# Gathering the rows of two expert tiles with one indirect DMA into 128 partitions

## The chip, the cores and the metric

The kernel runs on one core of a Trainium2 chip. The metric is the device time of one execution in microseconds (us), the median of several runs; lower is better.

## The reference, cut to what matters

One inference step of a hybrid decoder layer: two parallel head groups (a chunked state-space scan and a diagonal complex one), an output projection, then a mixture of experts over 520 tokens that are kept (512 prompt tokens and 8 sample tokens), then a norm. The change lies in the mixture of experts:

```python
def _hier_moe(x, rc_w, rc_b, rf_w, rf_b, w_gate, w_up, w_down):
    # coarse top-1 group of 4, then top-2 of the 8 experts in it; SwiGLU experts
    ...
    gates = p_sel * jnp.einsum('tk,tke->te', vals, jax.nn.one_hot(eid, MOE_EXPERTS, dtype=jnp.float32))
    out = jnp.zeros_like(t)
    for e in range(MOE_EXPERTS):               # 32 experts, d_model 1024, d_ff 512, float32
        h = jax.nn.silu(t @ w_gate[e]) * (t @ w_up[e])
        out = out + gates[:, e:e + 1] * (h @ w_down[e])
```

Each token goes to 2 of 32 experts, so 1040 rows of 1024 float32 (4 KB) are worked on. The weights of one expert are three matrices of 2 MB.

## The kernel before, in words

The head groups and the projection fill the first half of the program. Their result, 520 rows, is stored to `x_scr` in device memory. The router then sorts the 1040 row uses into *tiles*: T = 64 slots of one expert, at least one tile for each expert, in the experts' order. The routing of these inputs gives 34 tiles with 1 to 64 rows each; tiles 0 to 3 have 32, 49, 63 and 56. A slot without a row holds the token number 4096 (`ABSENT`), which is out of bounds for the gather and is skipped.

The index tables are made on TensorE out of one-hot matrices (L1056 to L1076, into PSUM banks 5 to 7) and evacuated: `tok_of` [64, 56] holds in column q the token of each slot of tile q (L2036), `dst_of` where the results go, `gate_of` and `root_of` the factors.

Then a loop over tiles runs on four engines at once. The order on each engine is the order of the code; semaphores tie them together.

- TensorE (`expert`, L1084): for each tile 16 gate matmuls (L1093), 16 up matmuls (L1102), 8 transposes of the next tile's rows (`x_transposes`, L1065), 2 transposes (L1109) and 8 down matmuls (L1118). A float32 matmul shows as two instructions in the profile, so one tile has 32 instructions of L1093. It loops exactly over the tiles there are.
- ScalarE (L1461): silu (L1467), staging of the next tile's gathered rows, scaled (L1472, waits for the semaphore `gath` of that tile), half of the result's eviction (L1476).
- VectorE (L2051): product of the two halves (L2058), two evictions (L2062, L2064), the other half of the result (L2072, L2075). `yadd` tells that a tile's result is complete.
- GpSimd (L677): for each tile the scatter of its result to `out_scr` (L662, waits for `yadd`), then an index copy (L687) and the gather of the tile four further on (L657) into `xg[u]`, whose four buffers are two pairs of partition halves: u = 0 and 2 in partitions 0 to 63, u = 1 and 3 in 64 to 127, u // 2 choosing the columns of `kxf`.

ScalarE, VectorE and GpSimd unroll four tiles (RING = 4) and loop over the tiles rounded up to a multiple of four; the turns past the last tile work on slots that are all absent.

SyncE issues the weight loads in the experts' order (`load_gate_up` L540, `load_down` L553): 4 buffers each for gate and up weights, 3 for down weights. The first ones are loaded ahead of the loop; the load of expert e waits until the tiles of expert e - 4 (or e - 3 for down) are through their matmuls. At the end SyncE waits for the scatters, loads `out_scr` back in five pieces (L578), VectorE adds the two rows of each token (L2082), ScalarE squares and sums (L1484, L1486), VectorE scales (L2094) and SyncE stores.

Of the kernel before, what the change touches and what calls it, by code (L numbers as in the profile page):

```python
# [28 lines left out]
I32 = mybir.dt.int32  # L29
ACT = mybir.ActivationFunctionType  # L30
ALU = mybir.AluOpType
AX = mybir.AxisListType

P = 128
D = 1024
# [9 lines left out]
NT = N - META  # L45
# [20 lines left out]
T = 64  # L66
MAXT = E + (2 * NT) // (T + 1)
IDXC = 56
TURN = 19
RING = 4  # L70
# [11 lines left out]
ABSENT = 4096.0  # L82
# [5 lines left out]
def build(nc, a):  # L88
    ctx = ExitStack()
    with ctx:  # L90
        def sb(name, shape, dt=F32):
            return ctx.enter_context(nc.sbuf_tensor("sb_" + name, shape, dt))

        def sem(name):
            return ctx.enter_context(nc.semaphore(name))
# [145 lines left out]
            "p (a t) -> p a t", t=IDXC) for i in range(2))  # L241
        side = [slice(0, T), slice(T, 2 * T)]
        xg = [kxf[side[u % 2], 2 * D * (u // 2):2 * D * (u // 2) + D] for u in range(RING)]
        yo = [kxf[side[u], D:2 * D] for u in range(2)]
        s5b = sb("s5b", [P, 14 * G5])
        Aj = s5b[:, 0:4 * G5].rearrange("p (o a g) -> p o a g", o=2, a=2)
# [15 lines left out]
        xds = sb("xds", [P, 8, NS])  # L262
        ysm = sb("ysm", [P, NS, 8])
        ssum = sb("ssum", [P, 5])
        tok_of = sb("tok_of", [T, IDXC], I32)
        gate_of = sb("gate_of", [P, IDXC])
        idc = [sb(f"idc{i}", [T, 1], I32)[:] for i in range(RING)]
        rwc = [sb(f"rwc{i}", [T, 1], I32)[:] for i in range(2)]
        cum = sb("cum", [1, E + 1], I32)
        gate = sb("gate", [P, 2, 5])  # L270
# [59 lines left out]
        wg_ld = [sem(f"wg_ld{i}") for i in range(GBUF)]  # L330
        wu_ld = [sem(f"wu_ld{i}") for i in range(GBUF)]
        wd_ld = [sem(f"wd_ld{i}") for i in range(DBUF)]
        gath = [sem(f"gath{i}") for i in range(RING)]
        idc_done, staged, xtr, xev, gmm, umm, silu, hr, htr, hev, dmm, yev = (sem(x) for x in (
            "idc_done", "staged", "xtr", "xev", "gmm", "umm", "silu", "hr", "htr", "hev", "dmm", "yev"))
        rwc_done, yadd, yo_free = sem("rwc_done"), sem("yadd"), sem("yo_free")
# [253 lines left out]
        def _(pl):  # L590
# [61 lines left out]
                    pl.wait_ge(h0s_st[b % 2], 16 * (b // 2))  # L652
                pl.dma_start(hout[b], h0b[b]).then_inc(h0s_st[b % 2], 16)

            def gather(u, index):

                nc.gpsimd.indirect_dma_start(xg[u], None, x_scr, bass.IndirectOffsetOnAxis(ap=index, axis=0),  # L657
                                             bounds_check=NT - 1, oob_is_err=False).then_inc(gath[u], 16)

            def scatter(u, rows_, index):  # L660

# [3 lines left out]
            pl.wait_ge(tab_ev, 1)  # L665
            pl.wait_ge(xs_st, 16 * 13)
            pl.wait_ge(x1t_mm, 10)
            gather(1, tok_of[:, 1:2])
            gather(0, tok_of[:, 0:1])
            pl.wait_ge(tab_mm, 5)  # L670
            gather(2, tok_of[:, 2:3])
            gather(3, tok_of[:, 3:4])
            pl.wait_ge(dst_done, 1)
            pl.wait_ge(gath[0], 16)
            scatter(1, xg[0], dst_of[:, IDXC - 1:IDXC])
# [1 line left out]
            with pl.Fori(0, (nt + RING - 1) // RING) as it:  # L677
                for u in range(RING):
                    nc.gpsimd.tensor_copy(rwc[u % 2], dst_of[:, bass.ds(it * RING + u, 1)]).then_inc(rwc_done, 1)
                    pl.wait_ge(rwc_done, it * RING + u + 1)  # L680
                    pl.wait_ge(yadd, it * RING + u + 2)
                    pl.nop(nofuse=True)
                    scatter(u % 2, yo[u % 2], rwc[u % 2])
                    pl.wait_ge(yst[(u + 1) % 2], (it * 2 + (u + 1) // 2) * 16 + 16 * ((u + 1) % 2))
                    pl.nop(nofuse=True)
                    pl.sem_inc(yo_free, 1)
                    nc.gpsimd.tensor_copy(idc[u], tok_of[:, bass.ds(it * RING + u + RING, 1)]).then_inc(idc_done, 1)  # L687
                    pl.wait_ge(idc_done, it * RING + u + 1)
                    pl.nop(nofuse=True)
                    gather(u, idc[u])  # L690

            for u in range(RING):
                pl.wait_ge(gath[u], ((nt + RING - 1) // RING) * 16 + 16)
            for u in range(2):
                pl.wait_ge(yst[u], ((nt + RING - 1) // RING) * 32 + 16 * u)
            pl.nop(nofuse=True)
# [3 lines left out]
        def _(pe):  # L700
# [353 lines left out]

            pe.wait_ge(oh_done, 1)
            for j in range(10):  # L1056
                last = mm(ps[0:T, 6, 256:256 + IDXC], oh_row[:, j, :], oh_tok[:, j, :], start=j == 0, stop=j == 9)
            last.then_inc(tab_mm, 1)
            for j in range(1, 10, 2):
                last = mm(ps[0:T, 7, 0:IDXC], oh_row[:, j, :], oh_tok[:, j, :], start=j == 1, stop=j == 9)  # L1060
# [72 lines left out]
        def _(ac):  # L1133
# [327 lines left out]
            with ac.Fori(0, (nt + RING - 1) // RING) as it:  # L1461
                for u in range(RING):
                    q = it * RING + u
                    ac.wait_ge(silu, q + 1)
                    ac.wait_ge(gmm, q + 1)
                    ac.wait_ge(hr, q + 1)
                    act_(sg, ps[:, 0, 0:256], ACT.Silu).then_inc(silu, 1)  # L1467

                    ac.wait_ge(staged, q + 1)
                    ac.wait_ge(xtr, q + 2)  # L1470
                    ac.wait_ge(gath[(u + 1) % RING], it * 16 + 16 + 16 * ((u + 1) // RING))
                    act_(xst, xg[(u + 1) % RING], ACT.Copy, scale=root_of[:, bass.ds(q + 1, 1)]).then_inc(staged, 1)  # L1472
                    ac.wait_ge(dmm, q + 2)
                    ac.wait_ge(yo_free, q + 1)
                    far, cols = side[1 - u % 2], slice(512 * (1 - u % 2), 512 * (1 - u % 2) + 512)
                    act_(yo[u % 2][:, cols], ps[far, 4, :], ACT.Copy, scale=gate_of[far, bass.ds(q, 1)]).then_inc(yev, 1)  # L1476
                ac.nop(nofuse=True)
# [13 lines left out]
        def _(dv):  # L1491
# [541 lines left out]
            dv.wait_ge(x1t_mm, 10)  # L2033
            V.tensor_copy(first[:, 512:1024], ps[64:128, 4, :]).then_inc(x1t_ev, 1)
            dv.wait_ge(tab_mm, 2)
            V.tensor_scalar(tok_of[:], ps[0:T, 6, 256:256 + IDXC], -1.0, ABSENT, ALU.mult, ALU.add).then_inc(tab_ev, 1)  # L2036
            dv.wait_ge(tab_mm, 3)
            ts(dst_f, ps[0:T, 7, 0:IDXC], 1.0, 2.0 * ABSENT, ALU.min, ALU.add)
            stt(dst_f, ps[0:T, 6, 256:256 + IDXC], -2.0, dst_f, ALU.mult, ALU.add)
# [11 lines left out]
            with dv.Fori(0, (nt + RING - 1) // RING) as it:  # L2051
                for u in range(RING):
                    q = it * RING + u
                    dv.wait_ge(yadd, q + 1)
                    dv.wait_ge(silu, q + 2)
                    dv.wait_ge(umm, q + 1)
                    dv.wait_ge(htr, q + 1)
                    V.tensor_tensor(hh.rearrange("p (j c) -> p c j", j=2), sg.rearrange("p (c j) -> p c j", j=2),  # L2058
                                    ps[:, 1, 0:256].rearrange("p (c j) -> p c j", j=2), ALU.mult).then_inc(hr, 1)
                    dv.wait_ge(htr, q + 2)  # L2060
                    dv.wait_ge(dmm, q + 1)
                    V.tensor_copy(ht.rearrange("p a b -> p (a b)"), ps[:, 3, 0:256]).then_inc(hev, 1)  # L2062
                    dv.wait_ge(xtr, q + 3)
                    V.tensor_tensor(xt, ps[:, 2, :].rearrange("p (k t) -> p k t", k=KD), bc(g8, 2, T), ALU.mult).then_inc(xev, 1)  # L2064

                    near, cols = side[u % 2], slice(512 * (u % 2), 512 * (u % 2) + 512)
                    others = slice(512 * (1 - u % 2), 512 * (1 - u % 2) + 512)
                    dv.wait_ge(staged, q + 1)
                    dv.wait_ge(gath[u], it * 16 + 16)
                    dv.wait_ge(yo_free, q + 1)  # L2070
                    dv.wait_ge(dmm, q + 2)
                    V.scalar_tensor_tensor(yo[u % 2][:, cols], ps[near, 4, :], gate_of[near, bass.ds(q, 1)], xg[u][:, cols],  # L2072
                                           ALU.mult, ALU.add)
                    dv.wait_ge(yev, q + 1)
                    V.tensor_tensor(yo[u % 2][:, others], yo[u % 2][:, others], xg[u][:, others], ALU.add).then_inc(yadd, 1)  # L2075
# [103 lines left out]
```

## Time and profile before

| | us |
|---|---|
| three runs, median (lowest to highest) | 1036.95 (1036.17 to 1039.53) |
| the profiled execution | 1035.65 |
| its span from the first to the last instruction | 1033.8 |
| TensorE busy | 938.7 (91%) |
| VectorE busy | 490.0 (47%) |
| ScalarE busy | 306.0 (30%) |
| GpSimd busy | 252.7 (24%) |
| share of the 16 DMA engines that the queue of SyncE's loads took | 67.9% |
| share that GpSimd's queue took | 6.1% |

The loop over tiles lies between about 533 and 1009 us. A busy share is an average over stages, so it doesn't say what sets the end; the rows further down are taken stage by stage. L and a number is a line of the kernel before. "<-" behind a time in brackets names what ended an engine's idle time.

### The profile page before, as it was taken

The page shows a single profiled execution, that of the slowest core. Times are in us where ns is not written, and L with a number is a line of the kernel's source. Part 1 is how long each engine was busy: PE and PEld are TensorE (multiplying, and loading weights), DVE is VectorE, ACT ScalarE, POOL GpSimd, SP SyncE. Part 2 cuts the span into 40 slices and gives each one's busy share as a digit, 9 for nine tenths or more (in the row PEclk, how much of TensorE's full clock was granted, in tenths as well). Part 3 has the DMA queues.
Part 4 walks back from the last instruction along what each step waited for, and adds up shares of the span by engine and source line. Part 5 has one row for each costly group of instructions (what it writes and reads, how often), then busy time and mean ns, then how long its engine had stood idle before and what let it go on. Part 6 is the DMA issues. An engine that isn't in the chain of part 4 may idle for free.

```text
span 1033.8 us, 16845 instructions
## 1 busy us (share of the span) xinstructions
PE 938.7 (91%) x6364; PEld 679.0 (66%) x6364; DVE 490.0 (47%) x843; ACT 306.0 (30%) x634; POOL 252.7 (24%) x511
## 2 busy tenths in 40 slices
PE   8999999999999999999989999999987787887880
PEld 7889779877787788998765555555554444444440
DVE  6999877344557779864452222222221111211217
ACT  3025323453314776223311212121211102111125
POOL 0100788888520011000011111111211101111113
PEclk9999999999999999999999999999999999999995
DMA  7685163121079748457499999999999999999976
GB/s 282 123 144 94 26 121 91 42 64 43 32 162 195 259 148 289 138 212 303 175 364 394 411 402 393 385 406 396 398 397 404 399 408 408 415 414 416 420 311 249
DMA packets 87845, 277.32 MB, mean 268 GB/s; under 512 B 37392, under 2 KB 56720, under 8 KB 70488
## 3 DMA queue, kind: packets, MB, share of 16 engines
q1 hardware_dynamic: 77520, 253.96, 67.9%
q0 software_dynamic: 8800, 19.60, 6.1%
q10 hardware_dynamic: 1456, 2.79, 0.8%
q8 instruction: 50, 0.82, 0.3%
q14 instruction: 19, 0.16, 0.1%
HBM read 262.17 MB, written 23.55 MB: 276 GB/s over the span
## 4 chain that ended last, share of the span: by engine, by line
PE 68%; DMA 21%; SPq 5%; DVE 3%; issue 1%; ACT 1%; ACTq 0%; POOLq 0%; DVEq 0%
PE ps L720 24%; DMA sb_arena<-w_up 17%; PE ps L987 9%; PE ps L1118 8%; PE ps L1102 7%; PE ps L1093 7%; PE ps L1065 2%; SPq L451 2%; DMA y_scr<-sb_arena 2%; SPq L545 2%; PE ps L752 1%; PE ps L811 1%; DVE sb_arena L2062 1%; PE ps L868 1%; PE ps L842 1%
## 5 line engine op out<-in xcount | busy, mean ns | idle before, releaser
L720 PE MATMUL ps<-sb_arena 128*128 128x260 f32 (+2 forms) x1152 | 264.9, 391 | 5.0 <-ACT sb_arena L1321 2.7
L720 PEld LDWEIGHTS ps<-sb_arena 128*128 128x128 f32 x1152 | 219.6, 192 | 50.3 <-issue 6.7
L1118 PE MATMUL ps<-sb_arena 128*64 128x512 f32 x544 | 129.3, 618 | 22.7 <-DVE sb_arena L2062 20.2
L1093 PE MATMUL ps<-sb_arena 128*64 128x256 f32 x1088 | 124.0, 380 | 17.4 <-issue 17.4
L1102 PE MATMUL ps<-sb_arena 128*64 128x256 f32 x1088 | 124.0, 380 | 16.2 <-DMA sb_arena<-w_up 16.2
L2058 DVE TENSOR_TENSOR sb_s5b<-sb_s5b,ps 128x256 f32<-128x256 f32 x36 | 22.4, 623 | 229.9 <-PE ps L1102 229.3
L1093 PEld LDWEIGHTS ps<-sb_arena 128*64 128x64 f32 x1088 | 84.2, 137 | 67.2 <-issue 39.2
L662 POOL DMA_INDIRECT out_scr<-sb_kxf,sb_rwc x36 | 33.1, 918 | 366.8 <-DVE sb_kxf L2075 357.6
L1102 PEld LDWEIGHTS ps<-sb_arena 128*64 128x64 f32 x1088 | 78.3, 137 | 58.4 <-DMA sb_arena<-w_up 22.6
L1476 ACT ACTIVATE sb_kxf<-ps,sb_gate_of 64x512 f32<-64x512 f32 x36 | 24.6, 682 | 274.5 <-PE ps L1118 273.2
L1118 PEld LDWEIGHTS ps<-sb_arena 128*64 128x64 f32 x544 | 38.8, 141 | 91.3 <-issue 63.4
L2072 DVE SCALAR_TENSOR_TENSOR sb_kxf<-ps,sb_gate_of,sb_kxf 64x512 f32<-64x512 f32 x36 | 27.0, 750 | 125.1 <-PE ps L1118 124.5
L1502 DVE TENSOR_TENSOR sb_arena<-sb_arena 128x64 f32<-128x64 f32 (+13 forms) x87 | 78.0, 896 | 15.8 <-DMA sb_arena<-ssm_in 10.3
L987 PE MATMUL ps<-sb_y_hi,sb_wo_hi 128*128 128x260 f32 x256 | 52.7, 287 | 1.0 <-issue 1.0
L987 PE MATMUL ps<-sb_y_lo,sb_wo_hi 128*128 128x260 f32 x256 | 51.5, 283 | 0.0
L987 PE MATMUL ps<-sb_y_hi,sb_wo_lo 128*128 128x260 f32 x256 | 51.4, 282 | 0.0
L657 POOL DMA_INDIRECT sb_kxf<-x_scr,sb_idc x36 | 35.8, 994 | 30.8 <-POOL sb_idc L687 27.3
L987 PEld LDWEIGHTS ps<-sb_y_hi,sb_wo_hi 128*128 128x128 f32 x256 | 39.5, 188 | 4.4 <-issue 4.3
L1065 PEld LDWEIGHTS ps<-sb_cst,sb_arena 64*128 64x128 f32 x280 | 33.5, 199 | 13.1 <-issue 13.1
L1472 ACT ACTIVATE sb_arena<-sb_kxf,sb_arena 64x1024 f32<-64x1024 f32 x36 | 41.3, 1147 | 0.9
L987 PEld LDWEIGHTS ps<-sb_y_lo,sb_wo_hi 128*128 128x128 f32 x256 | 39.5, 188 | 0.0
L987 PEld LDWEIGHTS ps<-sb_y_hi,sb_wo_lo 128*128 128x128 f32 x256 | 39.4, 188 | 0.0
(319 smaller groups left out, 1194.1 us busy)
## 6 DMA issues: line engine op xcount, KB each, us to landing
sb_arena<-w_gate SPq DMA_DIRECT2D x32, 2048.0 KB, 34.7
sb_arena<-w_up SPq DMA_DIRECT2D x31, 2048.0 KB, 35.5
sb_arena<-w_down SPq DMA_DIRECT2D x31, 2048.0 KB
sb_arena<-wi SPq DMA_DIRECT2D x27, 512.0 KB, 4.3
sb_arena<-w_out SPq DMA_DIRECT2D x16, 512.0 KB, 4.2
sb_arena<-ssm_in POOLq DMA_DIRECT2D x8, 512.0 KB, 9.5
sb_arena<-wglu SPq DMA_DIRECT2D x8, 512.0 KB, 5.2
o_ssm_s<-sb_arena POOLq DMA_DIRECT2D x8, 512.0 KB, 3.9
```

Source lines behind the costliest of these rows:

```text
L657: nc.gpsimd.indirect_dma_start(xg[u], None, x_scr, bass.IndirectOffsetOnAxis(ap=index, axis=0), bounds_check=NT - 1, oob_is_err=False).the ...
L662: nc.gpsimd.indirect_dma_start(out_scr, bass.IndirectOffsetOnAxis(ap=index, axis=0), rows_, None, bounds_check=2 * NT - 1, oob_is_err=Fals ...
L720: last = mm(ps[:, b0 + h, 0:t1 - t0], ring[w % 3][:, k, :], src[:, k, t0:t1], start=k == 0, stop=k == KD - 1)
L987: last = mm(ps[:, 2 * (o % 2) + h, 0:HALF], w_[:, k, :], y_[:, k, HALVES_T[h][0]:HALVES_T[h][1]], start=k == 0 and j == 0, stop=k == KD - ...
L1065: last = nc.tensor.transpose(ps[:, 2, k * T:(k + 1) * T], rows_[:, k::KD], cst[0:T, C_ID:C_ID + T])
L1093: last = mm(ps[64 * r:64 * r + 64, 0, 0:256], xt[:, k, :], Wg[i][:, k, 256 * r:256 * r + 256], start=k == 0, stop=k == KD - 1)
L1102: last = mm(ps[64 * r:64 * r + 64, 1, 0:256], xt[:, k, :], Wu[i][:, k, 256 * r:256 * r + 256], start=k == 0, stop=k == KD - 1)
L1118: last = mm(ps[64 * r:64 * r + 64, 4, :], ht[:, k % 2, 64 * (k // 2):64 * (k // 2) + 64], Wd[j][:, k, 512 * r:512 * r + 512], start=k == 0 ...
L1472: act_(xst, xg[(u + 1) % RING], ACT.Copy, scale=root_of[:, bass.ds(q + 1, 1)]).then_inc(staged, 1)
L1476: act_(yo[u % 2][:, cols], ps[far, 4, :], ACT.Copy, scale=gate_of[far, bass.ds(q, 1)]).then_inc(yev, 1)
L1502: link(V.tensor_tensor(o, x, y, op))
L2072: V.scalar_tensor_tensor(yo[u % 2][:, cols], ps[near, 4, :], gate_of[near, bass.ds(q, 1)], xg[u][:, cols], ALU.mult, ALU.add)
```

## The change

Tiles 2v and 2v + 1 of a group of four are fetched by one gather into all 128 partitions of one buffer, `xg_pair[v]`, with an index of 128 rows; the buffers themselves lie where they lay. The table `tok_of` becomes [128, 28]: its partitions 0 to 63 hold the even tiles, 64 to 127 the odd ones. For that, ten matmuls write the odd tiles' tokens to PSUM partitions 64 to 127, between the ten that write all tiles' tokens, and VectorE evacuates two pieces. The semaphores `gath` are two instead of four.

```diff
-        tok_of = sb("tok_of", [T, IDXC], I32)
+        tok_of = sb("tok_of", [P, IDXC // 2], I32)
-        idc = [sb(f"idc{i}", [T, 1], I32)[:] for i in range(RING)]
+        idc = [sb(f"idc{i}", [P, 1], I32)[:] for i in range(2)]
...
-            gather(1, tok_of[:, 1:2])
             gather(0, tok_of[:, 0:1])
             pl.wait_ge(tab_mm, 5)
-            gather(2, tok_of[:, 2:3])
-            gather(3, tok_of[:, 3:4])
+            gather(1, tok_of[:, 1:2])
...
                     pl.sem_inc(yo_free, 1)
-                    nc.gpsimd.tensor_copy(idc[u], tok_of[:, bass.ds(it * RING + u + RING, 1)]).then_inc(idc_done, 1)
-                    pl.wait_ge(idc_done, it * RING + u + 1)
-                    pl.nop(nofuse=True)
-                    gather(u, idc[u])
+                    if u % 2 == 1:
+                        v = u // 2
+                        nc.gpsimd.tensor_copy(idc[v], tok_of[:, bass.ds(it * 2 + v + 2, 1)]).then_inc(idc_done, 1)
+                        pl.wait_ge(idc_done, it * 2 + v + 1)
+                        pl.nop(nofuse=True)
+                        gather(v, idc[v])
...
             for j in range(10):
-                last = mm(ps[0:T, 6, 256:256 + IDXC], oh_row[:, j, :], oh_tok[:, j, :], start=j == 0, stop=j == 9)
+                mm(ps[0:T, 6, 256:256 + IDXC], oh_row[:, j, :], oh_tok[:, j, :], start=j == 0, stop=j == 9)
+                last = mm(ps[T:2 * T, 6, 256:256 + IDXC // 2], oh_row[:, j, :], oh_tok[:, j, 1::2],
+                          start=j == 0, stop=j == 9)
             last.then_inc(tab_mm, 1)
...
-                    ac.wait_ge(gath[(u + 1) % RING], it * 16 + 16 + 16 * ((u + 1) // RING))
+                    ac.wait_ge(gath[(u + 1) % RING // 2], it * 16 + 16 + 16 * ((u + 1) // RING))
...
-            V.tensor_scalar(tok_of[:], ps[0:T, 6, 256:256 + IDXC], -1.0, ABSENT, ALU.mult, ALU.add).then_inc(tab_ev, 1)
+            V.tensor_scalar(tok_of[0:T], ps[0:T, 6, 256:256 + IDXC:2], -1.0, ABSENT, ALU.mult, ALU.add)
+            V.tensor_scalar(tok_of[T:2 * T], ps[T:2 * T, 6, 256:256 + IDXC // 2], -1.0, ABSENT,
+                            ALU.mult, ALU.add).then_inc(tab_ev, 1)
...
-                    dv.wait_ge(gath[u], it * 16 + 16)
+                    dv.wait_ge(gath[u // 2], it * 16 + 16)
```

On TensorE, between the router and the gate matmuls of tile 0 (L1057 makes the token table, L1060 a mask, L1065 transposes tile 0's rows, L1072 and L1075 the factor tables), there stand before:

```order
L1051 MATMUL ps<-sb_kxf,sb_arena 64x512 x2
L1057 MATMUL ps<-sb_kxf 64x56 x10
L1060 MATMUL ps<-sb_kxf 64x56 x5
L1065 MATMUL ps<-sb_cst,sb_arena 128x64 x8
L1072 MATMUL ps<-sb_kxf 64x56 x10
L1075 MATMUL ps<-sb_s5b,sb_kxf 64x56 x10
```

and now, from the last of ten pairs of table matmuls on (line numbers of the changed kernel):

```order
L1058 MATMUL ps<-sb_kxf 64x56
L1059 MATMUL ps<-sb_kxf 64x28
L1063 MATMUL ps<-sb_kxf 64x56 x5
L1068 MATMUL ps<-sb_cst,sb_arena 128x64 x8
L1075 MATMUL ps<-sb_kxf 64x56 x10
L1078 MATMUL ps<-sb_s5b,sb_kxf 64x56 x10
```

Ten matmuls are added ahead of everything that follows on TensorE; nothing else moves there.

On GpSimd, in the loop, from the end of the scatter of u = 0 to the end of u = 1 (`rwc` and `idc` are the copied index columns, `yst` counts landed scatters), there stand before:

```order
L687 ISA [waits yst1]
L687 COPY sb_idc0<-sb_tok_of 64x1
L657 DMA sb_kxf<-x_scr,sb_idc0 64x1024 [waits idc_done]
L679 ISA
L679 COPY sb_rwc1<-sb_arena 64x1
L681 REGISTER_ALU [waits rwc_done]
L662 DMA out_scr<-sb_kxf,sb_rwc1 1040x1024 [waits yadd]
L684 ISA
L687 ISA [waits yst0]
L687 COPY sb_idc1<-sb_tok_of 64x1
L657 DMA sb_kxf<-x_scr,sb_idc1 64x1024 [waits idc_done]
```

and now:

```order
L678 ISA [waits yst1]
L678 COPY sb_rwc1<-sb_arena 64x1
L680 REGISTER_ALU [waits rwc_done]
L663 DMA out_scr<-sb_kxf,sb_rwc1 1040x1024 [waits yadd]
L683 ISA
L688 ISA [waits yst0]
L688 COPY sb_idc0<-sb_tok_of 128x1
L658 DMA sb_kxf<-x_scr,sb_idc0 128x1024 [waits idc_done]
```

The gather of the even tile has moved behind the scatter of the odd one; that of the odd tile stands where it stood, and fetches both.

On ScalarE, in the turn u = 3, where the first tile of the next four is staged, nothing moves (before is shown):

```order
L1467 ACTIVATE sb_s5b<-ps 128x256 [waits hr,gmm,silu]
L1470 REGISTER_ALU [waits staged]
L1471 REGISTER_ALU [waits xtr]
L1472 ISA [waits gath0]
L1472 ACTIVATE sb_arena<-sb_kxf,sb_arena 64x1024
L1476 ISA [waits yo_free,dmm]
L1476 ACTIVATE sb_kxf<-ps,sb_gate_of 64x512
```

What `gath0` stands for has changed: the gather of tile 4k + 4 alone before, that of tiles 4k + 4 and 4k + 5 now.

## Rows read from the trace of the kernel before

**Rows 1.** Windows: us, busy PE PEld DVE ACT POOL, clock, DMA share, GB/s.

```profile
540.00:745.00 205.00, 196.20 (x1471) 111.34 (x1469) 49.59 (x83) 40.76 (x53) 37.60 (x66) 1.00 1.01 398
745.00:1000.00 255.00, 208.04 (x1496) 119.81 (x1492) 49.30 (x82) 42.73 (x55) 38.70 (x68) 0.98 1.01 409
950.00:1000.00 50.00, 40.57 (x305) 23.91 (x303) 8.97 (x15) 9.44 (x12) 8.27 (x16) 1.00 1.00 415
```

**Rows 2.** DMA issues, windows 560:600 and 951:952: count, KB, median us to landing.

```profile
sb_arena<-w_gate SPq DMA_DIRECT2D x3, 2048.0 KB, 20.9
...
sb_arena<-w_gate SPq DMA_DIRECT2D x1, 2048.0 KB, 43.5
```

**Rows 3.** Chain that ended last, in order of time: start us, us, what.

```profile
942.18 41.08 DMA sb_arena<-w_up
...
994.70 3.67 PE ps L1093 x32
```

**Rows 4.** Timeline of the start: start us, us, engine, line, instruction.

```profile
528.35 1.37 PE L1057 MATMUL ps<-sb_kxf 128*64 128x56 f32 x20
...
529.76 0.21 DVE L2036 TENSOR_SCALAR sb_tok_of<-ps 64x56 int32<-64x56 f32 x1 [0.30 <-PE ps L1057]
...
530.86 1.00 POOL L657 DMA_INDIRECT sb_kxf<-x_scr,sb_tok_of  x1 [137.16 <-DVE sb_tok_of L2036]
...
534.57 0.93 POOL L657 DMA_INDIRECT sb_kxf<-x_scr,sb_tok_of  x1 [1.44 <-PE ps L1075]
...
537.34 0.33 SPq L545 DMA_DIRECT2D sb_arena<-w_gate  x1
```

**Rows 5.** Windows of 2 us at the start, columns as in rows 1.

```profile
536.00:538.00 2.00, 2.00 (x22) 1.91 (x20) 0.00 (x0) 0.62 (x1) 0.72 (x1) 1.00 0.90 211
538.00:540.00 2.00, 2.00 (x22) 1.91 (x20) 0.00 (x0) 1.96 (x3) 0.00 (x0) 1.00 1.08 303
```

**Rows 6.** DMA issues of the four first gathers: median us to landing.

```profile
sb_kxf<-x_scr,sb_tok_of POOLq DMA_INDIRECT x4, 5.7
```

**Rows 7.** Timeline of two stretches of the loop.

```profile
550.71 0.97 POOL L657 DMA_INDIRECT sb_kxf<-x_scr,sb_idc  x1 [0.84 <-POOL sb_idc L687]
...
562.72 1.15 ACT L1472 ACTIVATE sb_arena<-sb_kxf,sb_arena 64x1024 f32<-64x1024 f32 x1
...
565.60 1.09 PE L1065 MATMUL ps<-sb_cst,sb_arena 64*128 64x64 f32 x8
...
920.55 0.96 POOL L657 DMA_INDIRECT sb_kxf<-x_scr,sb_idc  x1 [0.85 <-POOL sb_idc L687]
...
936.78 1.15 ACT L1472 ACTIVATE sb_arena<-sb_kxf,sb_arena 64x1024 f32<-64x1024 f32 x1
```

**Rows 8.** Line 657 alone, window 545:1000, its transfers.

```profile
DMA to landing us min/median/max: 7.4/9.0/11.3
```

**Rows 9.** Part 5 of the page: count of the gate matmul's instructions, busy, mean ns.

```profile
L1093 PE MATMUL ps<-sb_arena 128*64 128x256 f32 x1088 | 124.0, 380 | 17.4 <-issue 17.4
```

**Rows 10.** Timeline behind the last matmul, GpSimd, ScalarE, VectorE.

```profile
1011.80 1.40 POOL L657 DMA_INDIRECT sb_kxf<-x_scr,sb_idc  x1 [0.85 <-POOL sb_idc L687]
...
1011.88 1.15 ACT L1472 ACTIVATE sb_arena<-sb_kxf,sb_arena 64x1024 f32<-64x1024 f32 x1
1014.30 0.68 ACT L1476 ACTIVATE sb_kxf<-ps,sb_gate_of 64x512 f32<-64x512 f32 x1 [1.27 <-POOLq L685]
...
1015.11 0.69 DVE L2075 TENSOR_TENSOR sb_kxf<-sb_kxf 64x512 f32<-64x512 f32 x1
1015.83 1.21 DVE L2082 TENSOR_TENSOR sb_arena<-sb_arena 8x1024 f32<-8x1024 f32 x1
...
1020.22 1.23 DVE L2082 TENSOR_TENSOR sb_arena<-sb_arena 128x1024 f32<-128x1024 f32 x1 [1.14 <-DMA sb_arena<-out_scr]
```

**Rows 11.** DMA issues, window 1018:1034, transfers without a valid row: us to landing.

```profile
out_scr<-sb_kxf,sb_rwc POOLq DMA_INDIRECT x1, 5.4
sb_kxf<-x_scr,sb_idc POOLq DMA_INDIRECT x1, 3.4
```

More of the change, by code:

```diff
@@ L243, in build @@
         xg = [kxf[side[u % 2], 2 * D * (u // 2):2 * D * (u // 2) + D] for u in range(RING)]
+        xg_pair = [kxf[:, 2 * D * v:2 * D * v + D] for v in range(2)]
         yo = [kxf[side[u], D:2 * D] for u in range(2)]
@@ L332, in build @@
         wd_ld = [sem(f"wd_ld{i}") for i in range(DBUF)]
-        gath = [sem(f"gath{i}") for i in range(RING)]
+        gath = [sem(f"gath{i}") for i in range(2)]
         idc_done, staged, xtr, xev, gmm, umm, silu, hr, htr, hev, dmm, yev = (sem(x) for x in (
@@ L653, in _, with gather @@
                 pl.dma_start(hout[b], h0b[b]).then_inc(h0s_st[b % 2], 16)
-            def gather(u, index):
-                nc.gpsimd.indirect_dma_start(xg[u], None, x_scr, bass.IndirectOffsetOnAxis(ap=index, axis=0),
-                                             bounds_check=NT - 1, oob_is_err=False).then_inc(gath[u], 16)
+            def gather(v, index):
+                nc.gpsimd.indirect_dma_start(xg_pair[v], None, x_scr, bass.IndirectOffsetOnAxis(ap=index, axis=0),
+                                             bounds_check=NT - 1, oob_is_err=False).then_inc(gath[v], 16)
             def scatter(u, rows_, index):
@@ L686, in _ @@
                     pl.sem_inc(yo_free, 1)
-                    nc.gpsimd.tensor_copy(idc[u], tok_of[:, bass.ds(it * RING + u + RING, 1)]).then_inc(idc_done, 1)
-                    pl.wait_ge(idc_done, it * RING + u + 1)
-                    pl.nop(nofuse=True)
-                    gather(u, idc[u])
-            for u in range(RING):
-                pl.wait_ge(gath[u], ((nt + RING - 1) // RING) * 16 + 16)
+                    if u % 2 == 1:
[4 more added lines that the diff above has]
+                        gather(v, idc[v])
+            for v in range(2):
+                pl.wait_ge(gath[v], ((nt + RING - 1) // RING) * 16 + 16)
             for u in range(2):
```

## The prediction

> **What bounds the kernel now.** Three views were read, in this order: the windows by stage, the chain of waits with the landing times of the weight loads, then the timeline around each place that the change touches. The windows [rows 1] tell the reader which resource is never free: from 540 to 1000 us the 16 DMA engines are booked at a share of 1.01 and move 398 to 415 GB/s, while TensorE is busy 196 of 205 us in the first half and 208 of 255 in the second. Up to 745 both look full. Which of them sets the end is read from the landings [rows 2]: a 2 MB gate load takes 20.9 us from issue to landing around 580 us and 43.5 us at 951 us, although 2 MB at 400 GB/s are 5 us. So loads queue ever deeper, TensorE frees buffers faster than they are filled, and from 745 us on it waits for weights: the chain has a w_up load that takes 41.08 us, to 983.3 [rows 3]. The last gate load, issued just after 951 and 43.5 us under way, lands at about 994.6; the last gate matmuls start at 994.70 [rows 2, 3]. The stream of expert weights, from its start at about 537 us to its end, is the clock of this kernel; what TensorE, ScalarE or GpSimd lose in between is paid from the queue. Two stretches are not covered by it: the start, where the queue is empty, and the tail behind the last matmul.
>
> **The start: matmuls for the wider index table.** Ten matmuls of 64x28 are added beside the ten of 64x56. The profile shows a matmul of this type as two instructions: 20 in 1.37 us, 68 ns each [rows 4]. Twenty more cost 1.37 us at the same price; at half the price, for half the columns, 0.7. TensorE is packed from there to the gate matmuls of tile 0, and SyncE issues the fifth gate load at 537.34 when these end [rows 4]. That load restarts the weight stream, whose earlier loads are then drained: from 536 to 538 us the DMA engines moved 211 GB/s, and 303 in the next 2 us [rows 5], with the four first gathers in flight. So nothing hides the delay: the stream starts at about 538.7. I take **+1.3 us**, bounds 0.7 and 1.4. The second evacuation of the table on VectorE (0.21 us, [rows 4]) delays only the first gather.
>
> **The start: where the first gathers fall.** Before, the first of four gathers starts at 530.86 and the third, tile 2's, at 534.57; their median from issue to landing is 5.7 us [rows 4, 6], so most of their rows are served in the gap ahead of the restarted stream, where they cost nothing. After, the first pair can start at 530.86 + 1.3 + 0.2 = 532.4, and the second, behind the later table, at 534.57 + 1.3 = 535.9, to land at 541.6 or later. The routing of these inputs gives 32, 49, 63 and 56 rows for tiles 0 to 3. The 119 rows of the second pair then run beside the weight stream instead of ahead of it: 119 x 4 KB = 0.49 MB, at 400 GB/s 1.2 us; some of it overlapped before too. I take **+1.0 us**, bounds 0 and 2 (a first pair that also comes too late). The sum of the start is +2.3 us, bounds 0.7 and 3.4. If tile 1 is staged some microseconds late because its rows now come with tile 0's, the weight loads already issued cover that.
>
> **The loop.** Of 40 gathers 20 go, 17 of them beside the weight stream, and 18 of 36 index copies; GpSimd is idle most of the time and nobody waits for it in the loop, so that is worth nothing. What matters is that an even tile's gather is issued one tile later: for tile 4k+4 behind the scatter of tile 4k+1, not 4k. In the stretch where TensorE is full, a gather issued at 550.71 would be wanted by the staging of 562.72: 12.0 us, and 1.7 more until the transposes at 565.60 (staging takes 1.15), so 13.7 [rows 7]. In the later stretch it is 920.55 to 936.78, 16.2 us. A 64-row gather lands in 7.4, 9.0 or 11.3 us (minimum, median, maximum) [rows 8]. For 128 rows the lower bound is that of 64 and the upper is twice it, 14.8 to 22.6; I take 12, the median plus one more descriptor build (0.97, [rows 7]) and about 2 us for twice the rows per engine, nearest to the 11.3 row. That gives stalls of 0 to 2 us on TensorE in the first stretch, covered by the 15 us of queued loads (20.9 less one load's own 5), and none in the second. **0 us**; the upper end is a rival below. The bytes are the same, and so is the stream's length.
>
> **The tail.** There are 34 tiles (1088 gate matmul instructions [rows 9], 32 a tile), but the loops of ScalarE, VectorE and GpSimd go in fours: 36 turns. In the last turn (q = 35) ScalarE stages a tile 36 that isn't there, and first waits for its gather. Before, that gather was issued after tile 32 and had landed long ago: staging ran at once and began at 1011.88 [rows 10]. After, it belongs to the pair issued behind the scatter of tile 33, where a gather stands at 1011.80 [rows 10]. Behind its landing now come, one after the other: staging 1.15, the ScalarE eviction 0.68, the VectorE add 0.69, two sums of fetched rows at 1.21 each, with gaps about 5.0 us; only then the third sum, which began at 1020.22 when its load had landed and from which the closing chain runs [rows 10]. So the delay is 1011.80 + landing + 5.0 - 1020.22 = landing - 3.4. The trace has two indirect transfers without a valid row in this stretch: a gather that lands in 3.4 us, a scatter in 5.4 [rows 11]. The out_scr loads are in flight just then, so I go by the scatter, plus 1.0 for building 128 descriptors: 6.4, a delay of **+3.0 us**. Bounds: 3.4 gives 0; the fastest gather under full load plus one build, 8.4, gives 5.0.
>
> **The sum.** The profiled execution took 1035.65 us, 1033.8 of it span. 1035.65 + 2.3 + 0 + 3.0 = 1040.95. The median of the runs is 1036.95, 1.3 above that execution, so the forecast for the median is **1042.2 us**, slower by 0.5%. A measurement of this kernel can tell about 0.3%, 3.1 us, from no change.
>
> **Rivals.** (1) Only one of the two terms is paid: the last gather lands in 3.4 us and the tail costs nothing, or the start is absorbed. For it: the 3.4 row, and that the start's second term is a matter of 2 us of overlap. Against: out_scr loads are in flight at 1012 us. Time: 1036.95 + 2.3 or + 3.0, so 1039.2 to 1040.0, within 0.3%. (2) Not slower, because each indirect transfer has a price on the full DMA engines and 17 go away. From 540 to 745 us, with many rows, the engines move 398 GB/s; from 950 to 1000, with few, 415 [rows 1]. If the whole difference, 4.1% of 205 us = 8.4 us, were the price of the some 33 indirect transfers there, each costs 0.25 us, and 17 fewer give 4.3 back: 1037.9, no change. It decides from 5.3/17 = 0.31 us each. Against it: the rows themselves are small packets and explain the difference as well. A page of the Trainium skill would have it larger: "DMA: Bandwidth & Descriptors", section "Anatomy of one DMA — SWDGE (gpsimd) path", puts a fixed 2.0 us on each such DMA. By that figure 17 fewer would be an estimated 34 us, 1008 us in all; but the page lays it to completion latency, and the DMA share of 1.01 [rows 1] leaves no idle time for it to fill. (3) The gather of 128 rows becomes the bound: at the upper 22.6 us it misses the later stretch's 16.2 + 3 by 3.4 us in each of some 8 pairs, 27 us: 1069. It decides from about 19 us, and no gather here took over 11.3.
>
> **How the numbers follow.** Both terms paid: 0.64. Rival 1: 0.21. Rival 2: 0.11, of which 0.05 beyond -0.3%. Rival 3: 0.04. The forecast is the likeliest. Its own bounds are 0.7 + 0 and 3.4 + 5.0 above the median, 1037.7 to 1045.4; rival 1 and half of rival 2 lie inside, the rest is left out. Range 1037.6 to 1045.6. Slower by over 0.3%: most of the forecast plus rival 3, 0.64. Within: rival 1, the rest of rival 2 and the low end of the forecast, 0.31. Faster: 0.05.
>
> **What would show it.** The fifth gate load issued 1.3 us later, and a poorer window from 536 to 540 us; w_up of expert 30 landing 2 to 3 us later than 983.3, with the DMA share still 1.01 from 545 us on; in the last turn ScalarE idle for 5 us ahead of staging, released by a gather, and the third sum 3 us further behind the last matmul than before. The prediction is wrong if the weights land no later, if that staging doesn't wait, or if the loads of the loop arrive faster.

## The result, and the profile of the changed kernel

The changed kernel took 1025.94 us (median of 4 runs, 1023.29 to 1031.62) and the kernel before, beside it, 1036.56: a ratio of 0.9893, 95% interval 0.9855 to 0.9930. It is faster by 1.1%, where 0.5% slower had been forecast. The profiled execution took 1027.16 us, 1025.3 of it span.

Executions differ by some microseconds in the stage ahead of the change, where all these kernels have the same code: the table matmuls (those that make the index table, line 1057 of before) began at 528.35 us in the profile of before, at 530.25 in this one, at 526.99 in another of this kernel and at 534.26 in one of a mended kernel further down. So spans are compared here in three pieces that each run fixes for itself: from the first table matmul to the issue of the fifth gate load (start), from there to the end of the last matmul (stream), from there to the end of the span (tail). Before: 8.99, 470.1 and 26.4 us. Changed: 8.96, 454.9 and 31.2 (the ends of matmuls are modelled, so 0.1 us means nothing). The stream gave back 15.2 us, the tail took 4.8, the start nothing, and 1.9 us of this profile fell ahead of all that by chance: 8.5 us less span in all.

The windows of the changed kernel, to lay beside [rows 1] (us, busy time of PE, PEld, DVE, ACT, POOL, clock, DMA share, GB/s; from 745 us on before moved 409 GB/s):

```profile
540.00:745.00 205.00, 196.01 (x1479) 112.44 (x1477) 49.53 (x83) 42.60 (x55) 28.84 (x50) 1.00 0.99 408
745.00:985.00 240.00, 203.17 (x1490) 116.47 (x1488) 49.29 (x83) 41.22 (x53) 28.80 (x50) 1.00 1.01 423
```

The DMA engines are as fully booked as before and move 3% more. A finer window shows where. Two stretches of 2 us of the kernel before: in the first only scattered rows run beside the weights (31 packets of 4 KB, of the scatter issued at 548.72 us), in the second the gathered rows of the gather issued at 550.71 us, which come from about 555 us on:

```profile
552.00:554.00 2.00, 2.00 (x20) 1.40 (x16) 0.60 (x1) 0.00 (x0) 0.00 (x0) 1.00 0.99 416
556.00:558.00 2.00, 2.00 (x12) 0.72 (x10) 0.00 (x0) 0.00 (x0) 0.00 (x0) 1.00 1.06 301
```

In the second the share is 1.06 and the rate 301 GB/s: the engines are busy, but each packet takes longer. In the changed kernel the gather issued at 565.31 us lands at 574.5, and while its rows arrive, from about 569 to 573.5, nothing of the kind is seen:

```profile
568.00:570.00 2.00, 1.49 (x12) 1.08 (x13) 1.39 (x3) 0.00 (x0) 0.00 (x0) 1.00 0.99 416
570.00:572.00 2.00, 2.00 (x12) 0.66 (x10) 0.26 (x1) 0.00 (x0) 0.00 (x0) 1.00 1.02 428
572.00:574.00 2.00, 2.00 (x16) 0.92 (x14) 0.38 (x1) 0.48 (x1) 0.00 (x0) 1.00 1.10 457
```

The single packets say the same. From 800 to 960 us a 16 KB packet of weights took 642 ns on average before and 616 after, and 98 of the 414 rows of 4 KB took 180 ns or more before (225 on average), none of 428 after. Packets of weights over 700 ns, 806 on average, were 338 of 2611 before and 4 of 2628 after, and before all but one of them began 4 to 10 us behind the issue of a gather, where its rows arrive. Scattered rows do no such thing: in the run without gathered rows (further down), in the same stretch, 248 of them took 160 ns on average and the 16 KB packets of weights 616.

The tail of the changed kernel, beside [rows 10] (start us, us, engine, line, instruction, idle time and who ended it):

```profile
990.46 3.65 PE L1121 MATMUL ps<-sb_arena 128*64 128x512 f32 x16 [0.52 <-DVE sb_arena L2067]
...
998.50 1.48 POOL L658 DMA_INDIRECT sb_kxf<-x_scr,sb_idc  x1 [0.85 <-POOL sb_idc L688]
...
1006.58 1.15 ACT L1475 ACTIVATE sb_arena<-sb_kxf,sb_arena 64x1024 f32<-64x1024 f32 x1 [8.00 <-DMA sb_kxf<-x_scr,sb_idc]
...
1008.46 0.69 DVE L2080 TENSOR_TENSOR sb_kxf<-sb_kxf 64x512 f32<-64x512 f32 x1 [6.42 <-ACT sb_kxf L1479]
...
1009.18 3.48 DVE L2087 TENSOR_TENSOR sb_arena<-sb_arena 8x1024 f32<-8x1024 f32 x3
```

ScalarE idles 8.00 us, released by the gather of tiles that don't exist, and the sums of the fetched rows (line 2087) run in one piece behind it: the chain that the prediction had drawn. By its sum, the landing less 3.4, a landing of 7.95 us makes about 4.5; 4.8 came.

### The profile page after: what moved, and what is told of

Read it like the earlier page. It is cut to its first block, busy times and chain, and to the rows that moved or that the text cites. A ratio compares the mean times of both kernels' runs of the same rounds, so it can differ in the third digit from the quotient of the medians.

```text
span 1025.3 us, 16809 instructions
## 1 busy us (share of the span) xinstructions
PE 937.5 (91%) x6384; PEld 678.0 (66%) x6384; DVE 489.5 (48%) x844; ACT 305.8 (30%) x634; POOL 233.5 (23%) x473
## 4 chain that ended last, share of the span: by engine, by line
PE 70%; DMA 20%; SPq 3%; DVE 3%; issue 1%; ACT 1%; POOL 0%; ACTq 0%; POOLq 0%; DVEq 0%
PE ps L721 23%; DMA sb_arena<-w_up 17%; PE ps L988 9%; PE ps L1105 8%; PE ps L1121 8%; PE ps L1096 7%; SPq L452 3%; PE ps L1068 2%; PE ps L753 1%; DMA y_scr<-sb_arena 1%; PE ps L812 1%; DVE sb_arena L2067 1%; PE ps L869 1%; PE ps L1112 1%; PE ps L843 1%
## 5 line engine op out<-in xcount | busy, mean ns | idle before, releaser
L1121 PE MATMUL ps<-sb_arena 128*64 128x512 f32 x544 | 124.2, 598 | 19.1 <-DVE sb_arena L2067 19.1
L1096 PEld LDWEIGHTS ps<-sb_arena 128*64 128x64 f32 x1088 | 83.1, 137 | 64.3 <-issue 35.6
L663 POOL DMA_INDIRECT out_scr<-sb_kxf,sb_rwc x36 | 35.7, 992 | 393.5 <-DVE sb_kxf L2080 392.6
L1105 PEld LDWEIGHTS ps<-sb_arena 128*64 128x64 f32 x1088 | 78.5, 137 | 55.2 <-DMA sb_arena<-w_up 19.1
L1121 PEld LDWEIGHTS ps<-sb_arena 128*64 128x64 f32 x544 | 37.0, 136 | 84.4 <-issue 57.1
L1514 DVE SCALAR_TENSOR_TENSOR sb_arena<-sb_arena,sb_pf 128x528 f32<-128x528 f32 x72 | 37.7, 524 | 2.5
```

What stands on the lines that cost most here:

```text
L663: nc.gpsimd.indirect_dma_start(out_scr, bass.IndirectOffsetOnAxis(ap=index, axis=0), rows_, None, bounds_check=2 * NT - 1, oob_is_err=Fals ...
L1096: last = mm(ps[64 * r:64 * r + 64, 0, 0:256], xt[:, k, :], Wg[i][:, k, 256 * r:256 * r + 256], start=k == 0, stop=k == KD - 1)
L1105: last = mm(ps[64 * r:64 * r + 64, 1, 0:256], xt[:, k, :], Wu[i][:, k, 256 * r:256 * r + 256], start=k == 0, stop=k == KD - 1)
L1121: last = mm(ps[64 * r:64 * r + 64, 4, :], ht[:, k % 2, 64 * (k // 2):64 * (k // 2) + 64], Wd[j][:, k, 512 * r:512 * r + 512], start=k == 0 ...
L1514: link(V.scalar_tensor_tensor(o, x, s, y, op0, op1))
```

## The experiments

Theory "partitions": a gather into partitions 0 to 63 (or 64 to 127) slows the weights that land beside it, one into all 128 doesn't. Rivals: a price of each transfer, and the place in time where the gathers stand. A *valid* row is that of a slot that holds a token; the *spare place* is a buffer that is written and that no tile reads. This table has, for each profiled execution, the three pieces in us and the median of the runs (that of the kernel before beside them was 1035.77 to 1037.53).

| kernel | start | stream | tail | median |
|---|---|---|---|---|
| before | 8.99 | 470.1 | 26.4 | 1036.56 |
| changed | 8.96 | 454.9 | 31.2 | 1025.94 |
| 64 rows, partitions 0 to 63 | 8.95 | 470.3 | 28.9 | 1037.15 |
| 64 rows, 16 to 79 | 8.96 | 470.2 | 29.0 | 1038.99 |
| 64 rows, 48 to 111 | 8.96 | 470.5 | 28.9 | 1039.62 |
| 64 rows, 32 to 95 | 8.96 | 456.8 | 29.1 | 1023.39 |
| 64 rows, each second of 128 | 8.96 | 454.6 | 29.0 | 1023.27 |
| no rows | 9.07 | 450.8 | 26.3 | 1016.32 |
| two of 64 at once | 9.08 | 469.0 | 33.9 | 1043.51 |
| changed, again | 8.96 | 454.7 | 29.3 | 1024.86 |
| changed, no last wait | 8.95 | 454.8 | 26.4 | 1020.85 |
| changed, one table | 8.96 | 453.7 | 29.2 | 1022.31 |
| changed, both mended | 8.96 | 453.8 | 26.5 | 1020.68 |

**The same gathers, other partitions.** The kernel before, all gathers from tile 2 on into one spare place, whose first partition is the only thing that differs between the two runs (the diff is cut; the other run has `0:0 + T`):

```diff
-        xg = [kxf[side[u % 2], 2 * D * (u // 2):2 * D * (u // 2) + D] for u in range(RING)]
+        xg = [kxf[side[u % 2], 0:D] for u in range(RING)]
...
+        spare = kxf[32:32 + T, 2 * D:3 * D]
...
-            def gather(u, index):
+            def gather(u, index, rows_=spare):
...
+                    pl.wait_ge(gath[(u + 3) % RING], it * 16 + 16 + 16 * (u > 0))
                     pl.nop(nofuse=True)
                     gather(u, idc[u])
```

> The kernel before, one gather of 64 rows a tile as there, but from the third tile on every gather writes one spare place in partitions 32 to 95, each waiting for the one before it to land; the tiles compute on the rows of the first two, so the output is not the reference's. Same count of transfers and same bytes. Stream from the fifth gate load to the last matmul: 470 us in the kernel before, 455 in the changed one. Theory 'partitions' (a gather into partitions 0 to 63 or 64 to 127 slows the weights while it lands, since its rows don't spread over the ways into the memory as the weights' rows do; 32 to 95 spread): stream 453 to 459, time 1020 to 1027. Rival 'price of each transfer': as before, stream 470, time 1036.

> The control for the other: the same kernel with the spare place in partitions 0 to 63, all else alike, the output again not the reference's. Theory 'partitions': stream 468 to 475, time 1034 to 1042, 12 to 18 us over the other. Rival 'price of each transfer': both the same within 2 us.

Measured: 1023.39 us against 1037.15, ratios to before of 0.9890 (0.9854 to 0.9925) and 1.0012 (0.9996 to 1.0028); streams 456.8 and 470.3. The whole gain is there with 64 rows and with every transfer of before still issued. The rows of the first gather in the loop arriving, in windows of 2 us, first with 0 to 63 (issued at 554.70, its rows come from about 558.4 to 563), then with 32 to 95 (issued at 552.27, its rows come from about 556 to 559.5):

```profile
558.00:560.00 2.00, 2.00 (x18) 1.07 (x16) 0.71 (x2) 0.68 (x1) 0.00 (x0) 1.00 1.02 360
560.00:562.00 2.00, 2.00 (x22) 1.35 (x20) 0.65 (x2) 0.00 (x0) 0.54 (x1) 1.00 1.02 299
562.00:564.00 2.00, 2.00 (x22) 1.29 (x18) 0.00 (x0) 1.42 (x2) 0.58 (x2) 1.00 0.97 332
```

```profile
556.00:558.00 2.00, 2.00 (x12) 0.65 (x10) 0.00 (x0) 0.00 (x0) 0.00 (x0) 1.00 0.95 403
558.00:560.00 2.00, 2.00 (x20) 1.21 (x18) 1.19 (x2) 0.68 (x1) 0.00 (x0) 1.00 1.08 457
560.00:562.00 2.00, 2.00 (x22) 1.30 (x20) 0.17 (x1) 0.00 (x0) 1.01 (x2) 1.00 0.99 410
```

While rows arrive it is 299 to 360 GB/s against 403 and 457, with the engines as fully booked; the last window, 410, is behind the rows. The price of each transfer falls: 17 more of them than the changed kernel has cost at most 456.8 - 454.9 = 1.9 us of stream, 0.1 each.

The tails of 29 us in these kernels, 2.5 more than before, have a cause of their own. Each gather waits for the one before it, so the last is issued later, and GpSimd's closing `DRAIN` ends the span: at 1036.6 us with 0 to 63, where SyncE had the outputs stored and was through at 1034.5.

**No gathered rows.**

```diff
-                    nc.gpsimd.tensor_copy(idc[u], tok_of[:, bass.ds(it * RING + u + RING, 1)]).then_inc(idc_done, 1)
+                    nc.gpsimd.tensor_copy(idc[u], tok_of[:, IDXC - 1:IDXC]).then_inc(idc_done, 1)
```

> The kernel before with every gather inside the loop given an index column of absent rows: 36 transfers are issued as before and none brings a row (840 rows of 4 KB, 3.4 MB, 8 us at 415 GB/s, are left out, so the output is not the reference's). Theory 'partitions': 15 us for the slowing and 8 for the bytes go: stream about 447, time about 1013. Rival 'price of each transfer': only the bytes' 8 us go: stream 462, time 1028.

Measured: 1016.32 us, ratio 0.9816 (0.9792 to 0.9841), stream 450.8. So the gathers of before cost 19.3 us of stream and those of the changed kernel 4.1. The time lies between the two forecasts of the expectation and nearer to that of "partitions". The 4.1 us are under the 8 us of the rows' bytes, and the forecast of 447 was too low, likely for one reason: with the weights arriving faster the queue runs dry once. From 650 to 685 us the DMA engines are booked at 1.01 before (393 GB/s), but at 0.84 without gathered rows and at 0.88 in the changed kernel, and TensorE is busy 33.45 of 35 us in all three, so a part of any gain is lost there. Without gathered rows, then changed:

```profile
650.00:685.00 35.00, 33.45 (x252) 18.84 (x250) 8.56 (x15) 6.58 (x9) 5.72 (x10) 1.00 0.84 333
650.00:685.00 35.00, 33.45 (x252) 18.99 (x250) 7.63 (x13) 5.96 (x8) 4.59 (x8) 1.00 0.88 350
```

**The changed kernel's places in time, 64 rows each.**

```diff
-                    gather(u, idc[u])
+                    if u % 2 == 1:
+                        for w in (u - 1, u):
+                            ...                    # copy the index column of w, wait for it
+                            gather(w, idc[w])
```

> The kernel before with the gathers where the changed kernel has them, at the end of each second turn, but still two of 64 rows, one issued right behind the other. Theory 'partitions': no gain, stream 468 to 474, time 1034 to 1042 with the tail's 3 to 5 us. Rival 'place' (what helps is that gathers stand at half as many points): stream near 455, time near 1026. Rival 'price of each transfer': as 'partitions', no gain.

Measured: 1043.51 us, ratio 1.0086 (1.0059 to 1.0114): slower. The stream keeps its 469.0 us, so neither the pairing nor the later place brings anything. The tail grows to 33.9, more than was expected. ScalarE's wait for the last gather is there (5.46 us; the last multiplication of the output ends 25.2 us behind the last matmul, where it was 23.3 before). The larger part comes behind that: 8.7 us from this multiplication to the span's end, 3.1 before. GpSimd issues its last gather at 1028.13 there, 22.0 us behind the last matmul, and at 1022.34 before, 15.0 behind it. Behind it comes GpSimd's closing `DRAIN`, 7.09 us long in both (line 90, durations in ns, then the start in us; before, then this kernel):

```profile
L90 POOLq DRAIN  x1: 7089/7089/7089, 1026.4 to 1026.4; - x1
L90 POOLq DRAIN  x1: 7089/7089/7089, 1032.7 to 1032.7; - x1
```

Before it ends at 1033.5, when SyncE is through as well (1033.6); here it ends at 1039.8, 5.2 us behind SyncE, and nothing else is left. What the `DRAIN` waits for the trace doesn't show. The time is near the 1042.2 of the forecast, but by other terms.

**Two more places.** In both, the first partition of the spare place alone:

> As the two kernels with a spare place, here partitions 16 to 79 (the tiles again compute on the rows of the first two). Streams so far: 470.3 us with the place at 0 to 63, 456.8 at 32 to 95. If the ways into the memory are shared out in steps of four partitions, and the two halves of 64 have different ways, this place reaches three quarters of them, a quarter of them twice over. Theory 'partitions', by ways: a stream in between, 459 to 468, time 1026 to 1034. Rival 'both halves' (it is enough that some rows lie in the upper 64): 455 to 458, time 1023. Rival 'all or nothing': 469 to 472, time 1037.

> The mirror of it, partitions 48 to 111: three quarters of the ways again, with 16 rows in the lower half and 48 in the upper. Theory 'partitions', by ways: the same as 16 to 79 within 3 us. Any theory by which the lower half alone is dear: faster than 16 to 79 by 5 us or more.

Measured: 1038.99 and 1039.62 us, streams 470.2 and 470.5. The two are alike, as expected, but not in between as theory "partitions" by ways had it, and a place that lies in both halves isn't enough. What had been called "all or nothing" came out.

**Each second partition.**

```diff
-        spare = kxf[32:32 + T, 2 * D:3 * D]
+        spare = kxf[::2, 2 * D:3 * D]
```

> As the kernels with a spare place, here each second partition of all 128 (0, 2, 4 to 126), 64 rows again; the tiles compute on the rows of the first two. Streams so far: 470.3 us at 0 to 63, 470.2 at 16 to 79, 470.5 at 48 to 111, 456.8 at 32 to 95. Both accounts that are left presume that the rows are dealt to the 16 DMA engines in order, four to each. Theory 'even' (what counts is that all ways into the memory get the same number of rows): each second partition is as even as can be, stream 455 to 459, time 1023. Theory 'own way' (what counts is that each engine writes by the way by which it writes the weights; with the rows in fours this holds for 32 to 95 alone): stream 466 to 473, time 1035 to 1040. Rival 'half' (a place within one half or off the multiples of 32 is dear for another reason): as 'even'.

Measured: 1023.27 us, ratio 0.9861 (0.9834 to 0.9887), stream 454.6. "Own way" in the form stated falls; "even" stands. "Half" isn't told apart from it by any run: 0 to 63 lies within one half, 16 to 79 and 48 to 111 begin off the multiples of 32, so it too has them dear.

The packets can be put in the order of the 16 engines, in this place as in the four others: a packet mostly begins within some 10 ns of another's end, and 16 chains come out, each with four rows (R) of a gather with 64 valid rows between packets of weights (w, 16 KB). One engine of each kernel, ns, in the first gather of the loop:

```
0 to 63      w613 R159 w914 R195 w924 R201 w925 R195 w821
16 to 79     w620 R159 w774 R219 w809 R219 w806 R219 w794
48 to 111    w613 R159 w813 R178 w821 R167 w833 R187 w794
32 to 95     w611 R159 w611 R159 w611 R159 w611 R159 w611
each second  w611 R159 w611 R159 w611 R159 w611 R159 w611
```

Each engine has four rows in every place, so the load isn't dealt unevenly. The slowing is of degree in the single packet (900 ns at 0 to 63, 800 at the two others, with the same cost of stream), but it falls on all 16 engines. At 0 to 63 it falls even on engines without a row: of the gather issued at 828.6 us the chains show 17 valid rows on nine engines, and the slowest packet of each of the other seven took 818 to 891 ns.

The same gather shows that the rows are not dealt in fours, as the expectation had presumed. The rows of a tile fill slots that follow one another, so 17 of them in fours would lie on five engines; here eight of the nine had two and one had one. So the form of "own way" that fell rested on a premise that doesn't hold, and an own way by another dealing is not ruled out.

The Trainium skill, page "SBUF — State Buffer", section "Door 1: The DMA port swizzle", has a formula for which of 16 ports of the memory a partition hangs on: by bits 2 to 4 of its number, and by bit 6. By it 0 to 63 reach eight ports with eight rows each, 16 to 79 and 48 to 111 twelve, four of them with eight rows, and 32 to 95, each second and all 128 reach all 16 evenly. That parts the six places as the runs do, dear where some port gets more than its share, but not by degree: 0 to 63 is no dearer than the two others. Another section of that page, "Can I just issue two DMAs to hit both halves?", says that only one transfer over all 128 partitions reaches all 16 ports; two places of 64 rows here were as cheap as all 128, which by that sentence one wouldn't expect. Which port a packet is written through no trace here names, so that ports are the cause is argued and not shown, and so is why engines without a row of the gather are slowed.

**Mending the tail.** ScalarE's last ring of four turns is taken out of its loop, and its last turn stages nothing:

```diff
+                    if ends and u == RING - 1:
+                        ac.sem_inc(staged, 1)
+                    else:
                         ac.wait_ge(gath[(u + 1) % RING // 2], it * 16 + 16 + 16 * ((u + 1) // RING))
                         act_(xst, xg[(u + 1) % RING], ...).then_inc(staged, 1)
...
+            last = nt * 127 // 512                # rings of four turns, less one
+            with ac.Fori(0, last) as it:
+                turns(it, False)
+            turns(last, True)
```

> The changed kernel once more, beside the three that mend it, so that they can be compared on one chip. About 1026 us; last matmul ends 31.2 us before the span does, where the kernel before has 26.4.

> The changed kernel, with ScalarE's last ring of four turns taken out of the loop and its last turn no longer waiting for, and staging, the rows of a tile that doesn't exist. Theory 'last gather' (the tail is 4.8 us longer since ScalarE waits for a gather issued after tile 33's scatter): from the last matmul to the span's end 25.5 to 28 in place of 31.2, time 3 to 5.5 us less, near 1021. Rival (the tail is longer by something else, such as the last scatter or the outputs' loads): within 1.5 us of the changed kernel.

Measured: 1020.85 us, ratio to before 0.9853 (0.9838 to 0.9867), beside 1024.86 and 0.9898 (0.9879 to 0.9916) of the changed kernel, run again beside it. Theory "last gather" held: 4.0 us less, and the tail is 26.4 us, that of the kernel before, where the changed kernel has 31.2 and 29.3 in its two profiles (there the same gather landed in 7.95 and in 6.03 us). The eviction of ScalarE's last turn, released by GpSimd's queue and no longer by a gather, and the sums behind it:

```profile
1004.97 0.68 ACT L1482 ACTIVATE sb_kxf<-ps,sb_gate_of 64x512 f32<-64x512 f32 x1 [2.56 <-POOLq L684]
...
1005.78 0.69 DVE L2088 TENSOR_TENSOR sb_kxf<-sb_kxf 64x512 f32<-64x512 f32 x1
...
1006.50 1.21 DVE L2095 TENSOR_TENSOR sb_arena<-sb_arena 8x1024 f32<-8x1024 f32 x1
```

**Mending the start.**

```diff
-                mm(ps[0:T, 6, 256:256 + IDXC], ...)
-                last = mm(ps[T:2 * T, 6, 256:256 + IDXC // 2], oh_row[:, j, :], oh_tok[:, j, 1::2], ...)
+                last = mm(ps[0:T, 6, 256:256 + IDXC], ...)
...
-            V.tensor_scalar(tok_of[T:2 * T], ps[T:2 * T, 6, 256:256 + IDXC // 2], ...)
+            V.tensor_scalar(tok_of[T:2 * T], ps[0:T, 6, 257:256 + IDXC:2], ...)
```

> The changed kernel without the ten extra matmuls: VectorE writes the upper half of the index table from the odd columns of the one that the first ten leave. Theory 'ten matmuls' (they delay the fifth gate load by 1.9 us, and with it the whole stream): the load at 537 to 538 in place of 539.2, time 1.0 to 2.0 us less, near 1024.5. Rival (the stream has slack later, so its start doesn't count): the load earlier, the time the same within 0.5 us.

Measured: 1022.31 us, ratio 0.9880 (0.9851 to 0.9908), which overlaps with the changed kernel's interval. Theory and rival of the expectation both missed, since they read 539.2 us against before's 537.3 without regard to where the stage had begun. Measured from the first table matmul the load is issued after 8.96 us with the ten matmuls and after 8.96 without, and after 8.99 before: they cost nothing up to there. What stays open is the stream behind it: 453.7 and 453.8 us in the two kernels with one table, 454.7 to 454.9 in the three with two.

**Both.** The two edits together:

> Both mendings together in the changed kernel. If both theories hold the gains add: 4 to 7.5 us less than the changed kernel, near 1020, and 1.2 to 1.9% less than the kernel before.

Measured: 1020.68 us (1019.31 to 1021.42), ratio 0.9849 (0.9834 to 0.9864): the fastest of the kernels that compute everything, 1.5% under before and 4.2 us under the changed one. Between the profiles of those two, 29.3 - 26.5 = 2.8 us are the tail's and 0.9 the stream's, for which no cause is known; against the tail's mending alone the time is 0.2 us less, which is within the noise.

## Why the prediction was wrong, point by point

**What bounds the kernel** was right: DMA share 1.01 from 745 us on, and in the chain w_up loads of 40 us and more right up to the last tiles. The last of them, which ended at 983.3 us before, ended at 970.0, where the prediction had expected 2 to 3 us later than before:

```profile
929.57 40.43 DMA sb_arena<-w_up
```

**The start, first term (+1.3 us)** was wrong: 0. The matmuls were costed one behind the other at 68 ns. The timeline of the changed kernel has them side by side, a matmul of line 1058 each 60 ns as it is without them, and one of line 1059 between each two:

```profile
530.25 0.26 PE L1058 MATMUL ps<-sb_kxf 128*64 128x56 f32 x1
...
530.35 0.22 PE L1058 MATMUL ps<-sb_kxf 128*64 128x56 f32 x1
530.40 0.22 PE L1059 MATMUL ps<-sb_kxf 128*64 128x28 f32 x1
530.41 0.22 PE L1058 MATMUL ps<-sb_kxf 128*64 128x56 f32 x1
...
531.46 0.75 PE L1063 MATMUL ps<-sb_kxf 128*64 128x56 f32 x10
...
539.21 0.33 SPq L546 DMA_DIRECT2D sb_arena<-w_gate  x1
```

The next group, line 1063, starts 1.21 us behind the first of line 1058; before it was 1.21 as well.

The Trainium skill, page "TensorE: Matmul & The Clock Gate", section "Part 3: Packing small matmuls — row/col tiling", states that small matmuls on different tiles of the array run concurrently; the results here go to partitions 0 to 63 and 64 to 127, and the trace agrees. The prediction had taken the price of one from a row in which they ran alone.

**The start, second term (+1.0 us)** shows nowhere: the stream of the changed kernel is as long as those with 32 to 95 and each second partition (454.9 beside 456.8 and 454.6), whose first gathers stand elsewhere. A cost of up to about 1 us can't be excluded.

**The loop (0 us)** is the step that failed. Its working on counts and landings held: a gather of 128 rows landed in 10.5 us in the middle and 11.5 at most (of the eight whose landing the trace tells), where 12 had been taken, and nobody in the loop lost more than 1.4 us to it. One term of the 12 was too dear: GpSimd is busy 1.03 us with a gather of 128 rows and 0.96 with one of 64, so the build that was put at 0.97 more costs 0.06. The sentence that fell is "The bytes are the same, and so is the stream's length". The first half is true. The second takes the rate of the engines as given, and the rate depended on which partitions the rows went to: the stream became 15.2 us shorter, and 64 rows at 32 to 95 instead of 0 to 63 make 13.5 of it without any pairing. The profile of before had it, in the difference of 398 and 415 GB/s of [rows 1], which the prediction noticed, and in windows of 2 us, which it didn't read inside the loop. It put the difference down to small packets, without looking at what a small packet took; scattered rows of the same size took 160 ns and slowed nothing.

**The tail (+3.0 us)** was right: 4.8 and 2.9 in two profiles, within its bounds, and the whole of it gone when the wait is. Its size hangs on the landing, put at 6.4 us; it was 7.95 and 6.03.

**The sum** for the profiled execution by what was measured: 1035.65 + 1.9 (chance, ahead of the start) + 0 - 15.2 + 4.8 = 1027.15, and 1027.16 came.

**Rival 2** had the right sign and a wrong cause. It needed 0.31 us for each transfer to turn the sign, and a transfer costs at most 0.1. The fixed 2.0 us that it quoted from the Trainium skill's page "DMA: Bandwidth & Descriptors", section "Anatomy of one DMA — SWDGE (gpsimd) path", and that the page lays to completion, are no cost of a stream that is kept full: 17 transfers more made at most 1.9 us, not an estimated 34. **Rival 3** didn't happen. **Rival 1** has the tail without the start, and so it was in the parts, but its time leaves out the stream.

## What to carry to other kernels

Equal bytes are not equal time on full DMA engines: before saying so of a small transfer, read the rate in windows of a few microseconds with and without it, and what its packets and its neighbours' take. Small rows written beside a large stream were cheap here in all 128 partitions, in every second and in 32 to 95, and dear in 0 to 63, 16 to 79 and 48 to 111, so the place of a small buffer is worth a trial of its own. A loop that runs past the last tile can wait for what was fetched for nobody, so look at the last turn whenever a fetch is moved to a later one.

## What the runs showed that had not been expected

- Gathers of 64 rows into partitions 0 to 63, 16 to 79 or 48 to 111 raised the 16 KB packets of weights of all 16 engines beside them from about 611 ns to some 800 to 925, and most of their own rows from 159 ns to between 170 and 250; into 32 to 95, each second partition or all 128 they raised nothing. Over this kernel that is 15 us of 1037. Scattered rows, read from 64 partitions, had no such price.
- Seventeen more indirect transfers with the same rows in all cost the full stream at most 1.9 us, about 0.1 each.
- Twenty matmul instructions of 128x28 between twenty of 128x56, with results in other partitions, took no time: 1.21 us to the next group with and without them.
- GpSimd's closing `DRAIN` (7.09 us before, 5.38 in the changed kernel) can end the span: with two gathers of 64 at once it ended 5.2 us behind SyncE, with nothing else left.
